# A decoder trunk on 8 cores: a new order in five places, and retention's first queries projected inside the first MLP

## The diff under test

Startup: the two small bias loads and the one-hot table are issued first, the wait for them no longer covers the qk gains, and chunks 1 to 3 of x wait for parts of the projection weight. Attention: the sample queries' projection is spread between score units and its splitting comes after the first masks; the ranges of the next phase and GpSimd's small arithmetic on them are done in turns 20 to 22 of a phase and not at its last turn. Retention's start: head 0's queries of rows 0 to 511 are projected before the MLP's last two turns, and the sample queries and keys of head 0 get banks 6 and 4. Retention: the cast of a sample state stands one place later, after its chunk's state cast, and in every fourth chunk the samples' output comes before the sample state's product. Second MLP: its turns rotate over four banks.

The diff, with less context, and without the unchanged body of the moved function, the new argument in `rotate`, and the declarations of the events:

```diff
...
 
+    sp.dma_start(out=k.rb32[:], in_=k.d_relb.rearrange("o (k h) -> (o k) h", h=8)).then_inc(*E.bias_in[0].up(0))
+    sp.dma_start(out=k.r31[:], in_=k.d_relb[:, 248:256].partition_broadcast(32)).then_inc(*E.bias_in[1].up(0))
     load(0)
...
     sp.dma_start(out=k.cst[:], in_=k.d_cst).then_inc(*E.cst_in.up(0))
-    sp.dma_start(out=k.rb32[:], in_=k.d_relb.rearrange("o (k h) -> (o k) h", h=8)).then_inc(*E.bias_in.up(0))
-    sp.dma_start(out=k.r31[:], in_=k.d_relb[:, 248:256].partition_broadcast(32)).then_inc(*E.bias_in.up(1))
-    sp.dma_start(out=k.qkg[:], in_=k.d_qkg.partition_broadcast(128)).then_inc(*E.bias_in.up(2))
+    sp.dma_start(out=k.qkg[:], in_=k.d_qkg.partition_broadcast(128)).then_inc(*E.bias_in[2].up(0))
     sp.dma_start(out=k.PT[:], in_=k.d_ptab.partition_broadcast(128)).then_inc(*E.s_pt.up(0))
     for c in range(1, 4):
+        sp.wait_ge(*E.win_in[c](0))
         load(c)
...
     wsrc = k.d_w_att_in.rearrange("(kc p) n -> p kc n", p=128)
+    g.dma_start(out=k.oneh[:], in_=k.d_oneh).then_inc(*E.oneh_in.up(0))
     g.dma_start(out=k.Win[:, 0:2, :], in_=wsrc[:, 0:2, :]).then_inc(*E.win_in[0].up(0))
-    g.dma_start(out=k.oneh[:], in_=k.d_oneh).then_inc(*E.oneh_in.up(0))
     for i in range(1, 4):
...
     v, E = k.nc.vector, k.E
-    v.wait_ge(*E.bias_in.last())
+    v.wait_ge(*E.bias_in[0](0))
+    v.wait_ge(*E.bias_in[1](0))
     v.tensor_tensor(out=k.rbd[:], in0=k.rb32[:], in1=k.r31[:], op=ALU.subtract).then_inc(*E.bias_w.up(0))
...
     v.tensor_tensor(out=k.rbl[:], in0=k.rbd[:], in1=k.rbh[:], op=ALU.subtract).then_inc(*E.bias_w.up(2))
-    v.tensor_scalar(out=k.gqs[:], in0=k.qkg[:, 0:128], scalar1=128.0 ** -0.5, scalar2=None, op0=ALU.mult).then_inc(*E.p_gq.up(0))
     v.wait_ge(*E.cst_in(0))
     v.tensor_copy(out=k.identb[:], in_=k.identf).then_inc(*E.ident.up(0))
+    v.wait_ge(*E.bias_in[2](0))
+    v.tensor_scalar(out=k.gqs[:], in0=k.qkg[:, 0:128], scalar1=128.0 ** -0.5, scalar2=None, op0=ALU.mult).then_inc(*E.p_gq.up(0))
     ch = k.dve_chain
...
     last.then_inc(*E.s_ht.up(0))
-    for u in score_units(0):
+    for i, u in enumerate(score_units(0) + score_units(1)):
         score(u)
-    pe.wait_ge(*E.wix_in(0))
-    pe.wait_ge(*E.s_hts(0))
-    for kc in range(8):
-        last = pe.matmul(k.ps[1][0:NS, 0:324], lhsT=k.hTS[:, kc, :], rhs=k.Wix[:, kc, :], start=(kc == 0), stop=(kc == 7))
-    last.then_inc(*E.s_zi.up(0))
-    for u in score_units(1):
-        score(u)
+        if i == 2:
+            pe.wait_ge(*E.wix_in(0))
+            pe.wait_ge(*E.s_hts(0))
+        if 2 <= i < 10:
+            kc = i - 2
+            last = pe.matmul(k.ps[1][0:NS, 0:324], lhsT=k.hTS[:, kc, :], rhs=k.Wix[:, kc, :], start=(kc == 0), stop=(kc == 7))
+            if kc == 7:
+                last.then_inc(*E.s_zi.up(0))
     pe.wait_ge(*E.s_wr(0))
...
     pe.transpose(pb[:, 8 * NS:9 * NS], k.kid[:].rearrange("p d i -> p (d i)"), k.identb[0:NS, 0:NS]).then_inc(*E.s_qt.up(0))
-    pe.wait_ge(*E.s_qs.last())
     for n, it in SLOTS:
         gs = gslot(n, it)
+        if gs == 1:
+            pe.wait_ge(*E.s_qs.last())
         if it == 0:
...
             if n > 1:
-                act.wait_ge(*E.c_mid[0](n - 1, NBIS - 1))
+                act.wait_ge(*E.c_cnt[0](n - 1, NBIS - 1))
         act.activation(out=k.junk[0][:, 0:N], in_=k.acc[s][:, 0:N], func=AF.Sign, bias=k.b_mid[:, s:s + 1], scale=-1.0,
...
                 gather_v(b + 2)
-        if it == NBIS - 1 and n + 1 < NPH:
-            for b in PAIRS[n + 1]:
-                range_small(b)
+        if it in (21, 22) and n + 1 < NPH:
+            range_small(PAIRS[n + 1][it - 21])
         if (n, it) == (NPH - 1, 0):
...
     v.tensor_copy(out=k.hTS[:].rearrange("p k t -> p (k t)"), in_=k.ps[0]).then_inc(*E.s_hts.up(0))
-    for u in score_units(0):
-        accumulate(u)
-    query_split()
-    for u in score_units(1):
+    for u in score_units(0) + score_units(1):
         accumulate(u)
...
         range_mx(b)
-    query_evac()
     masks(0)
+    query_split()
     for n, it in SLOTS:
...
         count(n, it)
+        if gs == 0:
+            query_evac()
         if 0 <= gs - SBIS_AT < NBIS:
...
         flag(n, it)
-        if it >= 20 and n + 1 < NPH:
-            (range_lo if it % 2 == 0 else range_mx)(PAIRS[n + 1][(it - 20) // 2])
+        if it in (20, 21) and n + 1 < NPH:
+            range_lo(PAIRS[n + 1][it - 20])
+            range_mx(PAIRS[n + 1][it - 20])
         for b in seq_at(gs, IDX_AT):
...
     def gain_turn(c):
-        if c >= 10:
-            pe.wait_ge(*E.n_ev[3](c - 2))
+        if c >= 12:
+            pe.wait_ge(*E.n_ev[3](c - 4))
+        elif c >= 10:
+            pe.wait_ge(*E.r_res(3, 15, c - 10))
         else:
             pe.wait_ge(*(E.r_ogt(3, S_CHUNK) if c == 8 else E.r_sa(3, 3)))
-        norm_pe(k, 3, c, 4 + c % 2)
+        norm_pe(k, 3, c, 4 + c % 4)
 
...
     if l == 0:
+        ret_qkproj(k, 0, 0, 0)
         turn(NT - 2)
...
             for c in turn_groups(ti):
-                norm_evac(k, 3, c, 4 + c % 2)
+                norm_evac(k, 3, c, 4 + c % 4)
         if fg == 1 and u - 20 < NT:
...
 
-def ret_qk_banks(ti, which):
+def ret_qk_banks(h, ti, which):
+    if h == 0 and ti == S_TILE:
+        return 4 if which else 6
     return 0 if which and ti in (0, S_TILE) else 2
...
 
+def ret_qkproj(k, h, ti, which):
+    pe, E = k.nc.tensor, k.E
+    t0, n = TT[ti]
+    bank = ret_qk_banks(h, ti, which)
+    if which == 0 and ti == (S_TILE if h else 0):
+        pe.wait_ge(*E.rw_in[0](h))
+        pe.wait_ge(*E.rw_in[1](h))
+    s = 4 * (ti - 1) + 2 * which
+    if h == 0 and ti in (0, S_TILE):
+        if ti == 0 and which == 0:
+            pe.wait_ge(*E.u_r(0, 7, 3, 4))
+            pe.wait_ge(*E.n_ev[2](3))
+    elif ti == S_TILE:
+        pe.wait_ge(*(E.r_res(h - 1, 14, 1) if which == 0 else E.r_gt(h - 1, 15)))
+    elif ti == 0:
+        pe.wait_ge(*E.r_rot(h, S_TILE, which, 1))
+    elif s == 0:
+        pe.wait_ge(*E.r_gt(h, S_CHUNK))
+    else:
+        pe.wait_ge(*E.r_res(h, s - 1, 1))
+    for part in range(2):
+        c0 = which * 256 + part * 128
+        for kc in range(8):
+            last = pe.matmul(k.ps[bank + part][:, 0:n], lhsT=k.Wqk[:, kc, c0:c0 + 128], rhs=k.HQ[:, kc, t0:t0 + n], start=(kc == 0), stop=(kc == 7))
+        last.then_inc(*E.r_qk.up(h, ti, which, part))
+
+
 def early_turns(h, s):
...
     pe, E = k.nc.tensor, k.E
-
...
     pe.wait_ge(*E.n_ev[2].last())
-    for ti in (S_TILE, 0):
-        for which in range(2):
-            qkproj(0, ti, which)
+    ret_qkproj(k, 0, 0, 1)
+    for which in range(2):
+        ret_qkproj(k, 0, S_TILE, which)
     for h in range(4):
...
                 outproj(h, s - 1, 2)
+            if cc == 3:
+                sample_out(h, ti)
             sample_state(h, s)
...
                     norm_pe(k, 3, c, 2 + c % 2)
-            if cc == 3:
-                sample_out(h, ti)
             if cc in (0, 2) and ti < 3:
-                qkproj(h, ti + 1, cc // 2)
+                ret_qkproj(k, h, ti + 1, cc // 2)
             og_T(h, s)
         if h < 3:
-            qkproj(h + 1, S_TILE, 0)
-            qkproj(h + 1, S_TILE, 1)
+            ret_qkproj(k, h + 1, S_TILE, 0)
+            ret_qkproj(k, h + 1, S_TILE, 1)
         for hf in range(2):
...
         if h < 3:
-            qkproj(h + 1, 0, 0)
+            ret_qkproj(k, h + 1, 0, 0)
         og_T(h, S_CHUNK)
         if h < 3:
-            qkproj(h + 1, 0, 1)
+            ret_qkproj(k, h + 1, 0, 1)
             for hf in range(2):
...
         vg_evac_s(h)
-        sample_cast(h, 0)
         vg_evac(h, 0)
...
             state_cast(h, s)
+            sample_cast(h, s)
             for c in early_turns(h, s):
...
                 vg_evac(h, s + 1)
-                sample_cast(h, s + 1)
             og_evac(h, s)
...
     v.wait_ge(*E.cstr_in(0))
+    rotate_first(0, 0)
     rotate_first(0, S_TILE)
-    rotate_first(0, 0)
     for h in range(4):
...
                 add(h, s - 1, 2)
-            sample_state(h, s)
             if cc == 3:
                 sample_add(h, ti)
+            sample_state(h, s)
             if h == 3 and s == 11:
```

More of the change, by code:

```diff
@@ L1755, in ret_pe @@
     pe, E = k.nc.tensor, k.E
[L1757 to L1777, removed]
     def vg(h, g, turned=()):
@@ L2045, in rotate @@
         t0, n = TT[ti]
-        bank = ret_qk_banks(ti, which)
+        bank = ret_qk_banks(h, ti, which)
         sc = 1.0 if which == 0 else 1.0 / 16
@@ L2380, in projection_events @@
     E.gn_in = dma_event(nc, "gn_in", range(4))
-    E.bias_in = dma_event(nc, "bias_in", range(3))
+    E.bias_in = dma_slots(nc, "bias_in", [[0]] * 3)
     E.oneh_in = dma_event(nc, "oneh_in", [0])
@@ L2494, in retention_events @@
     hso = [(h, s, half) for h, s in hs_s for half in range(2)]
-    htw = [(h, ti, w) for h in range(4) for ti in TILES for w in range(2)]
+    htw = [(h, ti, w) for h in range(4) for ti in (TILES if h else [0, S_TILE, 1, 2, 3]) for w in range(2)]
```

## The computation

```python
# per core: x is 2048 prompt rows and 64 sample rows of 1024
def layer0(x):                       # sparse softmax attention
    q, k, v, qi, ki, wi = split(rms_norm(x) @ w_att_in)
    score = einsum('th,ths->ts', wi, relu(einsum('thd,sd->ths', qi, ki)))
    sel = top_k(score, 256)          # causal; sample rows also see 2048 paged keys
    x = x + softmax(q @ k[sel] / sqrt(128) + t5_bias) @ v[sel] @ w_att_out
    return x + square(relu(rms_norm(x) @ w_mlp_in[0])) @ w_mlp_out[0]

def layer1(x):                       # retention, chunks of 128, 4 heads
    q, k, v, g = split(rms_norm(x) @ w_ret_in)
    q, k = rotate(q), rotate(k) / 16
    for each chunk:
        o = ((q @ k.T) * decay) @ v + (q * q_decay) @ S
        S = chunk_decay * S + (k * k_decay).T @ v
    # the sample rows: the same with a state of their own per sequence, 16 per core
    x = x + (rms(o) * silu(g)) @ w_ret_out
    return x + square(relu(rms_norm(x) @ w_mlp_in[1])) @ w_mlp_out[1]
```

## Baseline

| what | value |
|---|---|
| median of 3 runs | 2686.08 us (lowest 2682.55) |
| profiled execution | 2686.86 us; span of its slowest core 2685.8 us |
| spans of the 8 cores | 2657.9 to 2685.8 us |
| busy PE, DVE, ACT, POOL | 2254.5, 1761.7, 1217.2, 550.5 us |
| chain that ended last | PE 67%, issue 10%, DVE 8%, ACT 6%, DMA 5%, POOL 3% |
| one cast of a 128x1024 state, L2000 | 1045 ns, x64 |
| load of one sample state, issue to landing | 4.9 us median, 512 KB |

### Its profile

How to read it: one execution, slowest core, us unless ns; L and a number is a source line. 1 busy time by engine, 2 the same in 40 slices (tenths; PEclk the granted TensorE clock), 3 DMA queues, 4 the chain that set the end, 5 groups by cost and what they waited for, 6 DMA issues and landing times.

```text
span 2685.8 us, 47635 instructions; the slowest of 8 cores (2657.9 to 2685.8 us)
## 1 busy us (share of the span) xinstructions
PE 2254.5 (84%) x14844; PEld 1136.6 (42%) x14844; DVE 1761.7 (66%) x3168; ACT 1217.2 (45%) x1872; POOL 550.5 (20%) x1045
## 2 busy tenths in 40 slices
PE   5984444666777699999999798898998989999999
PEld 3543312434444444444444343443443434444444
DVE  2768898878766543556656676676775773665557
ACT  2656787878777624311112543343443456111210
POOL 1542343322333300000000122222222220000000
PEclk9986555878889899999999899999999999999999
DMA  7312301333335392121242034647356464112203
GB/s 144 121 57 63 81 15 32 64 63 63 64 64 89 55 205 42 32 33 32 32 63 55 26 116 135 142 126 181 108 134 144 126 143 70 32 32 33 47 1 130
DMA packets 114898, 214.64 MB, mean 80 GB/s; under 512 B 8832, under 2 KB 47232, under 8 KB 114656
## 3 DMA queue, kind: packets, MB, share of 16 engines
q0 software_dynamic: 57536, 98.36, 21.9%
q1 hardware_dynamic: 57120, 113.23, 13.1%
HBM read 252.37 MB, written 49.17 MB: 112 GB/s over the span
## 4 chain that ended last, share of the span: by engine, by line
PE 67%; issue 10%; DVE 8%; ACT 6%; DMA 5%; POOL 3%; DVEq 0%; ACTq 0%; POOLq 0%; SPq 0%
PE psall L1439 17%; PE psall L1465 16%; PE psall L1797 8%; PE psall L1901 4%; PE psall L1776 3%; DMA Wg<-w_ret_in 3%; PE psall L1332 2%; PE psall L385 2%; PE psall L758 2%; PE psall L735 2%; ACT junk L961 2%; PE psall L736 1%; ACT pT L922 1%; DMA stb<-st_in 1%; DVE stb L2126 1%
## 5 line engine op out<-in xcount | busy, mean ns | idle before, releaser
L1465 PE MATMUL psall<-W,U 128*128 128x512 bf16 (+1 forms) x2176 | 462.5, 379 | 0.0
L1439 PE MATMUL psall<-HQ,W 128*128 128x512 bf16 (+1 forms) x2560 | 461.9, 343 | 0.2 <-ACT R L1502 0.2
L1558 DVE SCALAR_TENSOR_TENSOR x<-psall,nrs,x 128x512 f32<-128x512 f32 (+1 forms) x544 | 404.2, 750 | 55.4 <-DVE x L1558 4.2
L1502 ACT ACTIVATE R<-psall 128x512 bf16<-128x512 f32 (+1 forms) x320 | 160.8, 521 | 612.5 <-PE psall L1439 611.3
L1537 DVE TENSOR_TENSOR U<-R 128x512 bf16<-128x512 bf16 (+1 forms) x320 | 116.2, 377 | 334.9 <-ACT R L1502 334.8
L1439 PEld LDWEIGHTS psall<-HQ,W 128*128 128x128 bf16 x2560 | 216.4, 98 | 248.5 <-issue 8.5
L1465 PEld LDWEIGHTS psall<-W,U 128*128 128x128 bf16 (+1 forms) x2176 | 204.6, 99 | 245.3 <-issue 7.2
L1134 DVE TENSOR_SCALAR_CACHE_REDUCE junk<-acc,b_mid 128x640 bf16<-128x640 f32 (+6 forms) x168 | 237.3, 1413 | 32.4 <-POOL b_mid L1006 11.7
L961 ACT ACTIVATE junk<-acc,b_mid 128x768 bf16<-128x768 f32 (+6 forms) x168 | 228.7, 1362 | 37.9 <-POOL b_mid L1016 22.1
L758 PE MATMUL psall<-Vall,pT 128*128 128x129 bf16 x1088 | 96.3, 236 | 84.1 <-ACT pT L922 60.9
L922 ACT ACTIVATE pT<-psall 128x1024 bf16<-128x1024 f32 (+1 forms) x144 | 139.0, 970 | 42.6 <-PE psall L736 28.5
(11 more groups left out here) (292 smaller groups left out, 3629.6 us busy)
## 6 DMA issues: line engine op xcount, KB each, us to landing
stb<-st_in SPq DMA_DIRECT2D x64, 512.0 KB, 4.9
r_s<-stb SPq DMA_DIRECT2D x64, 512.0 KB, 3.1
W<-w_mlp_in POOLq DMA_DIRECT2D x16, 1024.0 KB, 15.0
W<-w_mlp_out POOLq DMA_DIRECT2D x16, 1024.0 KB, 10.9
xs<-x_p SPq DMA_DIRECT2D x16, 512.0 KB, 4.9
x<-x_p SPq DMA_DIRECT2D x16, 512.0 KB, 9.4
RT<-rot SPq DMA_DIRECT2D x16, 512.0 KB, 6.7
y_p<-x SPq DMA_DIRECT2D x16, 512.0 KB, 2.6
```

The costliest lines, as they stand in the source:

```text
L1439: last = pe.matmul(k.ps[u % 4][:, 0:n], lhsT=k.W1[w1_slot(l, fg)][:, kc, ffc * 128:(ffc + 1) * 128], rhs=k.HQ[:, kc, t0:t0 + n], start=(kc ...
L1465: return pe.matmul(k.ps[4 + (fg * 34 + c * 2 + half) % 4][out_part(c, half), :], lhsT=k.U[fg % 2][:, j, cols(c)], rhs=k.W2[fg % 3][:, j, h ...
L1558: v.scalar_tensor_tensor(out=half_of(k, c, half), in0=k.ps[4 + u % 4][out_part(c, half), :], scalar=k.nrs[0:n, c:c + 1], in1=half_of(k, c, ...
```

## Expected

Each place touched was taken as a gap in TensorE's work that another engine or a load ends. The terms 7 + 4 + 21 + 5 + 20 + 4 + 3 = 64 us, nine tenths trusted, gave 2628 us, range 2600 to 2660 us.

## Timing with the edit

Run time went down by 0.60%.

The changed kernel takes 2669.46 us (median of 6 runs, lowest 2667.81) against 2684.47 us for the kernel before; the ratio is 0.9940, 95% interval 0.9924 to 0.9957. It is 0.6% faster, some 16 us, where 56 us were predicted: outside the range and far less than forecast. The ratios leave executions in which a die ran at a lower clock out; the medians don't.

What follows compares the result with a forecast made beforehand.

Steps and rivals of the forecast that it cites:

- Startup: Before the first projection: bias products, freed of a small gain load, end some 12 us sooner; the projection weight then limits: 7 us.
- Sample queries: Projection of the sample queries, hidden between attention's score units: perhaps 4 us more.
- Attention's boundaries: Ends of attention's phases: with the next range ready early, 3.5 us at each of six boundaries, 21 us.
- Retention's start: A projection of queries moves into the MLP's tail, where TensorE idles; first full value projection about 5 us sooner.
- Retention's heads: Head ends in retention: the later cast gives the state load more slack, 5 us at each of three head ends.
- the samples' new order: Retention: the quarter's reordered sample output gives about 4 us over the stage.
- The last head's end: End of retention's last head: the later cast gives 5 us, as at the three other head ends.
- Second MLP's banks: Second MLP: its extra banks give about 3 us.
- The rival for the other side: Retention: sample cast of 1.05 us before value and gate evacuation in 64 chunks eats 67 us; time about 2690 us.

## Looking back

### Why the prediction was wrong

The prediction was 2628 us, 56 us less than before. The kernel gained 16 us, a ratio of 0.9940. **The main cause of the gain is the later cast of the sample state.** Alone on the kernel before it gives a ratio of 0.9971; taken out of the changed kernel it leaves 0.9975. It takes away ScalarE's wait for a state load in the last chunks of a head: with 14.6, 12.9 and 12.9 us for them before, on the mean of the cores, and 9.7 us after on all cores. Some 3 us of its 9 are on the mean of the cores; the rest is that the slowest core no longer falls behind. The other edits together keep about 7 us, as two places got about 5 us slower each. **The main cause of the shortfall are the boundaries of attention, with 20 us.**

- **Startup, predicted 7 us sooner: wrong in sign.** The bias products were to end 12 us sooner, freed of a small gain load, and then only the projection weight was to be waited for. The first step held: they end at 27.9 us instead of 38.8, mean of the cores. The second failed, as it left out VectorE's evacuation of them, which moved from 40.3 to 45.6 us: the new waits in front of the loads of x hold chunk 1 until 30.7 us, and VectorE evacuates the bias behind that chunk's norm. The first product came 4.7 us later, at 46.1 us. With the three waits taken out it came at 38.9 us, 2.5 us ahead of the kernel before, so even then 7 us was too much.
- **Sample queries, 4 us:** 2.8 us in the stretch between projection and first masks, 35.9 us in every kernel here with this edit and 38.7 in every one without. Near in size; the edit was not run alone.
- **Attention's boundaries, 21 us predicted, 1.4 us measured: the largest error.** The step that failed took the 5 us from the start of GpSimd's range arithmetic to the mask's evacuation as a wait that the edit removes, 3.5 us of it at each of six boundaries, from the chain at one of them. The chain names only what ended last. At that one, GpSimd's arithmetic ran beside VectorE's masks and TensorE's transposes of them, and these were done only 0.8 us before the evacuation: with the early ranges alone on the kernel before it came 10.0 us behind the start of the last count instead of 10.6. Two of the six boundaries never waited for the range. Two gave 3.0 and 3.2 us, close to the 3.5, one gave 1.7, and one grew by 2.4, where two reductions now delay a key evacuation. That makes 6 us, and some 4 us of it came back as longer phases in between, for a cause that stays open: from the first to the last phase's mask evacuation it took 710.8 us against 713.0.
- **Retention's start, 5 us predicted, 2.5 us measured.** The projection did move into the MLP's tail, but its rotation did not. VectorE stands at the barrier between the stages, which opens at 1499.7 us on core 4 when the MLP's last transposes are evacuated, and then waits 3.7 us for a load of gains that the rotation doesn't read. It starts at 1503.9 us and works through two rotations of 4.3 us each and the samples' two. TensorE had the products ready and waited 6.1 us for VectorE. The edit was not run alone, but from the first MLP's last product to the first evacuation of v it took 30.1 to 30.2 us in every kernel here that has it and 32.4 to 32.6 in every one that hasn't.
- **Retention's heads: right in mechanism, too large in size.** That the later cast gives the load more slack held. From the first to the last evacuation of v the cores took 648.3 us instead of 658.1, where 15 us for three heads' ends and 4 us for the samples' new order were predicted. The last chunks of the three heads gave 11.3 us, and 2.9 us of it were lost again behind them: the next weight is issued earlier, but from the last chunk to the next head's first v it takes about 1 us longer per head. The chunks before the last ones gave 1.6 us; with the new order and the early cast they gave 4.3, so the late cast cost 2.7 us there, most of it in the third head.
- **The last head's end, 5 us predicted, 4.8 us lost.** The prediction carried over to the fourth head what held for the others. Its last chunk never waited for a state: 9.4 us before and after. What it has is turns for the second MLP, and the new order puts the samples' output in front of them. Cast and output put back in that chunk alone, the stretch from the last evacuation of v to the second MLP takes 15.7 us instead of 20.8. With only the cast put back, in all chunks, it stays at 20.3, so the output's place is the cost.
- **Second MLP's banks, 3 us:** 2.5 us, near the forecast. This edit was not run alone either; the stretch from that MLP's first product to its first down product took 63.0 to 63.9 us in every kernel here with the edit and 65.0 to 66.7 in every one without.
- **The rival for the other side** (the cast's new place costs 1.05 us in each of 64 chunks, 67 us) didn't come. ScalarE does wait 2.4 us for v behind the cast in some chunks, but 0.3 us in others. The chunks come in pairs: with the late cast alone on the kernel before, one of a pair got about 1 us longer (9.7 to 10.7) and the other about 1 us shorter (8.8 to 7.8), and all chunks but the last of each head took 515.1 us instead of 514.7 together.

The sum was thus missed mainly by the boundaries (20 us), startup (12 us), the last head (10 us) and the other heads (9 us). The metric softens this: the slowest core gains more than the mean of the cores (9.7 us), because the wait that went away differed by core; with the late cast put back alone the mean rose by 3.4 us and the time by 9. First to last evacuation of v took 651.4 to 664.0 us by core before and 646.0 to 650.3 us after.

### What to carry to other kernels

Before a wait on the chain is counted as a gain, look at the timeline of the other engines in that stretch: only what exceeds the next path is won, and here that path was 1 us shorter on the mean of six boundaries and 3 us at two of them, so one boundary doesn't speak for the others. A wait that is put in front of a load to leave bandwidth to another delays everything that its reader's engine has queued behind it; follow that queue to its end. Work moved earlier on one engine helps only if its reader may start: look for barriers and loads that the reader waits for without using them. Put the consumer of a load that competes with others as late in its engine's order as the data allow, and treat the last turn of a loop by itself: what follows it may be another stage.

### What the runs showed of the hardware

- A load's time varies with what is in flight: 512 KB of state lands in 4.9 us at the median and took 11.83 us beside the next head's first weights, the store of another state and the load of a rotation table, and the wait differed between 10.7 and 18.0 us of last chunk from core to core in one execution. By the Trainium skill, page DMA: Bandwidth & Descriptors, section Queues, rings and completion order, each DMA engine takes turns between its queues packet by packet; the trace agrees with it: in the 15 us from 1655 us on core 4 of the kernel before, the queue of the weights moved 1.05 MB and that of the states 2.41 MB, so the state load was stretched and not held behind the weights.
- The early loads of x and the weight hardly hurt each other where it counts: an early chunk of x took 30.5 us to land beside the weight, yet the whole projection, whose first chunk needs all of the weight, took only 1.1 us more than where x had been held back.
- A GpSimd operation on one column took 2.29 us beside VectorE's masks and 0.28 us with VectorE idle.
